# Expert weights laid out over the partitions in rows of 4 KB instead of blocks of 16 KB, in a mixed transformer kernel

## The chip, the cores and the metric

The kernel runs on one core of a Trainium2 chip. The metric is the device time in microseconds of one execution of the whole program, the median of three runs.

## The reference, cut to what matters

The reference sends 256 tokens of width 1024 through two layers (an mLSTM mixer, then a gated linear attention mixer), each followed by a mixture of experts, and then through one attention layer and a convolutional feed-forward layer. All of it is float32. The change touches the mixture of experts alone:

```python
def ec_moe(x, w_router, w_gate, w_up, w_down):
    B, N, _ = x.shape
    cap = CAPACITY_FACTOR * N // N_EXPERTS          # 32 tokens per expert, 16 experts
    aff = jax.nn.softmax(jnp.einsum('bnd,de->bne', x, w_router).astype(jnp.float32), axis=-1)
    gates, idx = lax.top_k(jnp.swapaxes(aff, 1, 2), cap)
    bidx = jnp.arange(B)[:, None, None]
    xin = x[bidx, idx]
    h = jax.nn.silu(jnp.einsum('becd,edf->becf', xin, w_gate)) * jnp.einsum('becd,edf->becf', xin, w_up)
    out = jnp.einsum('becf,efd->becd', h, w_down) * gates[..., None].astype(x.dtype)
    return jnp.zeros_like(x).at[bidx, idx].add(out.astype(x.dtype))
```

Each expert has three matrices of 1024 x 1024 float32, 4 MB each. Two layers of 16 experts make 96 such matrices, 403 MB of the 500 MB that the kernel reads.

## The kernel before, in words

All weights pass through a ring in SBUF of eight slots (SLOTS) of 2 MB, 16 KB in each of the 128 partitions. The tiles have fixed numbers: 0 to 7 for the mLSTM, 8 to 103 for the experts of layer 0 (T_MOE), 104 to 111 for the second mixer, 112 to 207 for the experts of layer 1, and then attention and feed-forward. The SyncE program issues one transfer for each tile in that order. Ahead of each it waits until TensorE has counted up `tile_used` for the tile that was in the slot, eight tiles earlier. TensorE waits for the slot's `landed` semaphore ahead of the first product that reads a tile.

An expert takes six tiles (TPE): two for gate, two for up, two for down, each with half of the matrix rows. In `experts` (L400 to L411) partition p of a half gets four neighbouring rows of the matrix, which are 16 KB in one piece. Row 4p + k of the half is then chunk k of partition p.

TensorE's `moe` works in four groups (g) of four experts (j). `gather` (L846) picks the tokens of the group's experts out of x_tok by products with the 0/1 matrix `sel`; since the weights' rows are 4p + k, it reads x_tok with a step of four columns (x_chunk, L844) as the stationary operand. `up_products` (L864) multiplies the 32 tokens of an expert with a tile: 16 products of a 128 x 32 stationary operand and a 128 x 256 moving operand. They go in sets of four that write four partition quarters of one bank, and quarter q takes every fourth column of the weights (`w[:, k, q::4]`, L871), so that the hidden activations come out in the order that the down matrix wants. After ScalarE and VectorE have made silu(gate) x up, TensorE turns it (L891, L894), multiplies with the two down tiles (L902, 512 columns at a time), and adds the result to the tokens (L912).

In a group's first expert the second half of the gather (`gather(1)`) stands between the first and the second gate tile. Other weights are loaded by `columns` (L393), each piece 2 KB long; the up matrix of the feed-forward (L448) comes in pieces of 1 KB, and its down matrix (L453) in pieces of 4 KB, four of them for each partition, with 512 KB between one and the next in memory.

Of the kernel before, what the change touches and what calls it, by code (L numbers as in the profile page):

```python
# [23 lines left out]
P = 128  # L24
S = 256
TT = S // P
# [16 lines left out]
CAP = 2 * S // E  # L43
EG = P // CAP
# [10 lines left out]
SLOTS = 8  # L55
# [51 lines left out]
def build_in(nc, t, out, ctx):  # L107
# [19 lines left out]
    x_tok_t = sbuf("x_tok", TT * D)  # L127
# [8 lines left out]
    x_tok = x_tok_t[:, :].rearrange("p (t d) -> p t d", t=TT)  # L136
# [64 lines left out]
    hidT = turned_t[:, 0:S].rearrange("p (c n) -> p c n", c=2)  # L201
# [120 lines left out]
    def slot(n):  # L322
        s = n % SLOTS
        return ring[:, s * TILE:(s + 1) * TILE]
# [57 lines left out]
    @block.sync  # L382
    def _(sp):
        def free(n):

            if n >= SLOTS:
                sp.wait_ge(tile_used, n - SLOTS + 1)

        def load(n, src, dst=None):
            free(n)  # L390
            sp.dma_start(slot(n) if dst is None else dst, src).then_inc(landed[n % SLOTS], 16)

        def columns(n, w, first, count):  # L393

            v = w.rearrange("(k p) n -> p k n", p=P)
            for j in range(count):
                load(n + j, v[:, :, first + 512 * j:first + 512 * (j + 1)],
                     slot(n + j).rearrange("p (k n) -> p k n", k=KC))

        def experts(layer):  # L400

            ws = [t[w][layer].rearrange("e (r p k) n -> e r p (k n)", p=P, k=4)
                  for w in ("moe_w_gate", "moe_w_up", "moe_w_down")]
            base = T_MOE[layer]
            with sp.Fori(0, NG) as g:
                for j in range(EG):
                    for c in range(TPE):
                        n = TPE * j + c
                        sp.wait_ge(tile_used, g * (EG * TPE) + (base + n - SLOTS + 1))
                        src = ws[c // 2][bass.ds(g * EG + j, 1), c % 2].rearrange("e p n -> p (e n)")  # L410
                        sp.dma_start(slot(n), src).then_inc(landed[n % SLOTS], 16)  # L411

        for tt in range(TT):
            sp.dma_start(x_tok[:, tt], t["x"][0, tt * P:(tt + 1) * P]).then_inc(x_landed[tt], 16)
            if tt == 0:
                sp.dma_start(consts[:, :], t["const_main"]).then_inc(const_landed, 16)

        w_in = t["mlstm_w_in"][0].rearrange("(k p) n -> p k n", p=P)
        for c, s_ in ((0, first_half_landed), (S, landed[0])):
            sp.dma_start(slot(0).rearrange("p (k n) -> p k n", k=KC)[:, :, c:c + S], w_in[:, :, c:c + S]  # L420
                         ).then_inc(s_, 16)

        sp.dma_start(wgate, w_in[:, :, 3072:3088]).then_inc(small_landed[0], 16)
        sp.dma_start(gate_bias, t["mlstm_gate_b"][0].rearrange("a b (c o) -> (a b c) o", o=1)
                     ).then_inc(small_landed[0], 16)
        sp.dma_start(rel_T, t["rel_bias_2"].rearrange("h b -> b h"), allow_slow_non_contiguous=True
                     ).then_inc(small_landed[1], 16)
        sp.dma_start(dist_hot, t["const_onehot"]).then_inc(small_landed[1], 16)
        columns(T_MLSTM + 1, t["mlstm_w_in"][0], 512, 5)
        columns(T_MLSTM + 6, t["mlstm_w_out"][0], 0, 2)  # L430
        experts(0)

        columns(T_GLA, t["gla_w_in"][0], 2 * H * DK, 1)
        columns(T_GLA + 1, t["gla_w_in"][0], 0, 2)
        columns(T_GLA + 3, t["gla_w_in"][0], 2 * H * DK + 512, 3)
        columns(T_GLA + 6, t["gla_w_out"][0], 0, 2)
        experts(1)
        columns(T_QKV, t["w_qkv_2"][0], 2 * D, 1)
        columns(T_QKV + 1, t["w_qkv_2"][0], 0, 4)
        columns(T_QKV + 5, t["w_qkv_2"][0], 2 * D + 512, 1)  # L440
        columns(T_WO, t["w_o_2"][0], 0, 2)
        up = t["w_up_2"][0].rearrange("(k p) (h n) -> p k h n", p=P, h=2)
        for i in range(UPT):
            n = T_UP + i
            free(n)
            dst = slot(n).rearrange("p (k h n) -> p k h n", k=KC, h=2)
            for h in range(2):
                sp.dma_start(dst[:, :, h, :], up[:, :, h, S * i:S * (i + 1)]).then_inc(landed[n % SLOTS], 16)  # L448
        down = t["w_down_2"][0].rearrange("(k p) n -> p k n", p=P)
        for i in range(N_DOWN):  # L450
            n = T_DOWN + i
            k = min(4, FB - 4 * i)
            load(n, down[:, 4 * i:4 * i + k, :], slot(n)[:, 0:k * D].rearrange("p (k n) -> p k n", k=k))  # L453
# [121 lines left out]
    def _(pe):  # L575
        mm = nc.tensor.matmul
# [234 lines left out]
        def moe(layer, use):  # L811
# [28 lines left out]
            last.then_inc(slotsT_done, 1)  # L840
            pe.wait_ge(sel_ready, 2 * layer + 1)
            base, n0, m0 = T_MOE[layer], E * layer, NG * layer

            x_chunk = x_tok_t[:, :].rearrange("p (t r n k) -> p t r k n", t=TT, r=2, k=4)  # L844
            with pe.Fori(0, NG) as g:
                def gather(half):  # L846

                    for k in range(4 * half, 4 * half + 4):
                        for tt in range(TT):
                            last = mm(PS[half][:, (k % 4) * P:(k % 4 + 1) * P], x_chunk[:, tt, k // 4, k % 4, :],  # L850
                                      sel[:, tt, bass.ts(g, P)], start=(tt == 0), stop=(tt == TT - 1))
                    last.then_inc(xin_done, 1)

                gather(0)
                for j in range(EG):
# [8 lines left out]
                    def up_products(c, r, bank):  # L864

                        w = tile(c + r)
                        for k in range(4):
                            for q in range(4):
                                last = mm(bank[q * CAP:(q + 1) * CAP, 0:S],  # L869
                                          xinT[:, 4 * r + k, j * CAP:(j + 1) * CAP],  # L870
                                          w[:, k, q::4],  # L871
                                          start=(r == 0 and k == 0), stop=(r == 1 and k == 3),
                                          skip_group_check=True)
                        last.then_inc(tile_used, 1)
# [22 lines left out]
                    for r in range(2):  # L897
                        w = tile(4 + r)
                        for i in range(2):
                            for k in range(4):  # L900

                                last = mm(PS[i][k * CAP:(k + 1) * CAP, :],  # L902
                                          hidT[:, r, k * CAP:(k + 1) * CAP],
                                          w[:, k, i * 512:(i + 1) * 512],
                                          start=(r == 0), stop=(r == 1), skip_group_check=True)
                        last.then_inc(tile_used, 1)
# [802 lines left out]
```

## Time and profile before

| quantity | value |
|---|---|
| median of three runs | 1728.66 us (1728.19 to 1730.81) |
| the profiled execution's own time | 1730.81 us |
| its span in the profile | 1729.0 us |
| TensorE matmul busy | 1550.6 us (90%) |
| VectorE, ScalarE, GpSimd busy | 288.1, 230.8, 68.6 us |
| moved by the DMA engines | 500.58 MB, mean 290 GB/s |
| mean granted TensorE clock | 0.974 |

The span is what the rows are measured in, from the first to the last instruction. Matmuls are pipelined, and their ends are modelled, so 90% does not say that TensorE is the limit all the time. A "packet" is one piece that a DMA engine moves; the counts of packets by size tell how a transfer was cut up.

### The profile page before, as it was taken

The numbers are of one execution on the slowest core, as the hardware profiler recorded it, in microseconds if no ns is written. First come the engines' busy times: TensorE is split into PE (matmuls) and PEld (weight loads), VectorE is DVE, ScalarE is ACT, GpSimd is POOL, SyncE is SP. The second block draws the span as 40 slices with busy tenths as digits, with TensorE's granted clock in tenths as the row PEclk, the third lists the DMA queues.
The fourth block names the chain that finished last, engine by engine and source line by source line (L and its number), as shares of the span: only waits on it lengthen the run. The fifth ranks groups of instructions, "written<-read, shape, count | busy, mean of one in ns | idle before, by whom it ended". The sixth has DMA issues, their size and how long they took to land.

```text
span 1729.0 us, 20117 instructions
## 1 busy us (share of the span) xinstructions
PE 1550.6 (90%) x8647; PEld 788.7 (46%) x8647; DVE 288.1 (17%) x685; ACT 230.8 (13%) x430; POOL 68.6 (4%) x86
## 2 busy tenths in 40 slices
PE   6999799998988978998799898988987999999997
PEld 5554423423223225665433433323224855788843
DVE  0134300000000002354400000000003022222211
ACT  1022101001001000341110100001001022121200
POOL 1000100000000000161100000000000000000000
PEclk9999899999999999999899999999998999999999
DMA  9813499999999999312499999999999630444200
GB/s 321 310 65 122 160 428 427 430 427 429 430 427 429 430 417 362 146 50 90 167 392 428 428 429 428 429 429 427 430 425 384 228 117 5 146 146 146 74 0 24
DMA packets 84751, 500.58 MB, mean 290 GB/s; under 512 B 6092, under 2 KB 30784, under 8 KB 60128
## 3 DMA queue, kind: packets, MB, share of 16 engines
q1 hardware_dynamic: 81520, 489.05, 69.6%
q0 software_dynamic: 3184, 10.87, 1.8%
q8 instruction: 34, 0.56, 0.1%
q14 instruction: 13, 0.11, 0.0%
HBM read 498.83 MB, written 1.07 MB: 289 GB/s over the span
## 4 chain that ended last, share of the span: by engine, by line
PE 73%; DMA 18%; DVE 5%; ACT 2%; issue 1%; POOL 0%; SPq 0%; DVEq 0%; ACTq 0%
PE bank L869 19%; DMA weight_ring<-in_moe_w_down 12%; PE bank L988 9%; PE bank L617 7%; DMA weight_ring<-in_moe_w_up 5%; PE bank L656 5%; PE bank L912 5%; PE bank L902 5%; PE bank L634 4%; PE bank L1020 4%; PE bank L850 4%; PE bank L622 2%; PE bank L798 1%; DVE phase_room L1597 1%; PE bank L924 1%
## 5 line engine op out<-in xcount | busy, mean ns | idle before, releaser
L869 PE MATMUL bank<-weight_ring,phase_room 128*32 128x256 f32 x4096 | 474.5, 632 | 22.7 <-DMA weight_ring<-in_moe_w_up 9.6
L869 PEld LDWEIGHTS bank<-weight_ring,phase_room 128*32 128x32 f32 x4096 | 147.5, 127 | 332.8 <-issue 310.0
L902 PE MATMUL bank<-weight_ring,phase_room 128*32 128x512 f32 x1024 | 125.2, 624 | 46.0 <-ACT phase_room L1200 25.1
L988 PE MATMUL bank<-xT,weight_ring 128*128 128x256 f32 (+1 forms) x768 | 153.2, 362 | 1.6 <-DVE xT L1290 0.9
L912 PE MATMUL bank<-phase_room 128*128 128x512 f32 x256 | 119.8, 612 | 31.8 <-DVE phase_room L1597 31.8
L988 PEld LDWEIGHTS bank<-xT,weight_ring 128*128 128x128 f32 x768 | 136.0, 190 | 18.6 <-ACT xT L1049 2.1
L617 PE MATMUL bank<-xT,weight_ring 128*128 128x256 f32 x512 | 115.8, 389 | 5.0 <-DMA weight_ring<-in_mlstm_w_in 4.4
L617 PEld LDWEIGHTS bank<-xT,weight_ring 128*128 128x128 f32 x512 | 99.8, 196 | 21.7 <-issue 6.0
L1594 DVE TENSOR_TENSOR phase_room<-phase_room,bank 128x256 f32<-128x256 f32 x32 | 13.5, 421 | 536.5 <-PE bank L869 536.5
L912 PEld LDWEIGHTS bank<-phase_room 128*128 128x128 f32 x256 | 46.9, 193 | 110.9 <-ACT phase_room L1202 63.5
L634 PE MATMUL bank<-weight_ring,xT 128*128 128x512 f32 x192 | 90.6, 623 | 2.4 <-ACT phase_room L1066 0.9
L656 PE MATMUL bank<-weight_ring,xT 128*128 128x512 f32 x192 | 83.7, 594 | 3.7 <-DVE xT L1290 1.8
L902 PEld LDWEIGHTS bank<-weight_ring,phase_room 128*32 128x32 f32 x1024 | 29.8, 112 | 116.3 <-issue 57.3
L1020 PE MATMUL bank<-weight_ring,phase_room 128*128 128x512 f32 x176 | 75.7, 592 | 0.0
L850 PEld LDWEIGHTS bank<-phase_room,x_tok 128*128 128x128 f32 x256 | 61.4, 328 | 11.0 <-issue 10.3
L850 PE MATMUL bank<-phase_room,x_tok 128*128 x256 | 62.6, 398 | 1.6 <-DVE phase_room L1571 1.6
L634 PEld LDWEIGHTS bank<-weight_ring,xT 128*128 128x128 f32 x192 | 37.9, 202 | 45.5 <-issue 42.6
L656 PEld LDWEIGHTS bank<-weight_ring,xT 128*128 128x128 f32 x192 | 36.1, 190 | 48.4 <-issue 43.5
L1665 DVE SCALAR_TENSOR_TENSOR phase_room<-bank,phase_room 128x255 f32<-128x255 f32 (+1 forms) x88 | 36.4, 475 | 109.8 <-ACT phase_room L1257 109.4
L1597 DVE COPY phase_room<-bank 128x512 f32<-128x512 f32 x32 | 22.1, 691 | 192.0 <-PE bank L902 192.0
L1200 ACT ACTIVATE phase_room<-bank 128x512 f32<-128x512 f32 x32 | 19.1, 597 | 254.2 <-PE bank L894 254.2
L1020 PEld LDWEIGHTS bank<-weight_ring,phase_room 128*128 128x128 f32 x176 | 33.4, 190 | 41.7 <-issue 41.6
(226 smaller groups left out, 954.2 us busy)
## 6 DMA issues: line engine op xcount, KB each, us to landing
weight_ring<-in_moe_w_gate SPq DMA_DIRECT2D x64, 2048.0 KB, 29.2
weight_ring<-in_moe_w_up SPq DMA_DIRECT2D x64, 2048.0 KB, 25.7
weight_ring<-in_moe_w_down SPq DMA_DIRECT2D x64, 2048.0 KB, 26.7
weight_ring<-in_w_up SPq DMA_DIRECT2D x22, 1024.0 KB, 7.7
weight_ring<-in_gla_w_in SPq DMA_DIRECT2D x6, 2048.0 KB, 20.6
weight_ring<-in_w_qkv SPq DMA_DIRECT2D x6, 2048.0 KB, 22.7
weight_ring<-in_mlstm_w_in SPq DMA_DIRECT2D x5, 2048.0 KB, 18.9
weight_ring<-in_w_down SPq DMA_DIRECT2D x5, 2048.0 KB, 8.9
```

The costliest lines, as they stand in the source:

```text
L617: last = mm(PS[b0 + c // 2][:, (c % 2) * S:(c % 2 + 1) * S], w[:, k, c * P:(c + 1) * P], xT[:, k, :], start=(k == 0), stop=(k == KC - 1))
L622: last = mm(PS[b0 + tt][:, :], xT[:, k, tt * P:(tt + 1) * P], w[:, k, :], start=(k == 0), stop=(k == KC - 1))
L634: last = mm(bank[:, :], xT[:, k, tt * P:(tt + 1) * P], w[:, k, :], start=(k == 0), stop=(k == KC - 1), skip_group_check=True)
L656: last = mm(PS[4 + 2 * tt + j][:, :], xT[:, k, tt * P:(tt + 1) * P], w[:, k, :], start=(k == 0), stop=(k == KC - 1))
L850: last = mm(PS[half][:, (k % 4) * P:(k % 4 + 1) * P], x_chunk[:, tt, k // 4, k % 4, :], sel[:, tt, bass.ts(g, P)], start=(tt == 0), stop=( ...
L869: last = mm(bank[q * CAP:(q + 1) * CAP, 0:S], xinT[:, 4 * r + k, j * CAP:(j + 1) * CAP], w[:, k, q::4], start=(r == 0 and k == 0), stop=(r ...
L902: last = mm(PS[i][k * CAP:(k + 1) * CAP, :], hidT[:, r, k * CAP:(k + 1) * CAP], w[:, k, i * 512:(i + 1) * 512], start=(r == 0), stop=(r == ...
L912: last = mm(PS[4 + 2 * tt + i][:, :], selT[:, tt * P:(tt + 1) * P], exp_t[:, i * 512:(i + 1) * 512], start=False, stop=True, skip_group_ch ...
L988: last = mm(PS[bank_pair + c // 2][:, at + tokens.start:at + tokens.stop], w[:, k, c * P:(c + 1) * P], xT[:, k, tokens], start=(k == 0), s ...
L1020: last = mm(PS[4 + 2 * tt + j][:, :], ffh[:, k, tt * P:(tt + 1) * P], w[:, k - 4 * i, j * 512:(j + 1) * 512], start=(k == 0), stop=(k == F ...
L1597: v.tensor_copy(exp_t[:, 512:1024], PS[1][:, :]).then_inc(exp_dve, 1)
L1665: last = v.scalar_tensor_tensor(dst, u, conv_cols[:, 2 - back, n:n + 1], dst, ALU.mult, ALU.add)
```

## The change

The rows of a half matrix are spread the other way: row 128k + p of the half goes to chunk k of partition p. One partition's share is now four rows of 4 KB, 128 rows apart in the matrix. With this the hidden dimension is in its natural order, so the gather reads 128 neighbouring columns of x_tok, the gate and up products read 256 neighbouring columns of the weights, and the down product picks its piece of `hidT` by the row block kk that the tile's chunk belongs to. Number, size and order of transfers, of products and of waits stay as they were.

```diff
-            ws = [t[w][layer].rearrange("e (r p k) n -> e r p (k n)", p=P, k=4)
+            ws = [t[w][layer].rearrange("e (r k p) n -> e r p k n", p=P, k=4)
                   for w in ("moe_w_gate", "moe_w_up", "moe_w_down")]
...
-                        src = ws[c // 2][bass.ds(g * EG + j, 1), c % 2].rearrange("e p n -> p (e n)")
-                        sp.dma_start(slot(n), src).then_inc(landed[n % SLOTS], 16)
+                        sp.dma_start(slot(n).rearrange("p (k n) -> p k n", k=4),
+                                     ws[c // 2][bass.ds(g * EG + j, 1), c % 2].rearrange("e p k n -> p (e k) n")
+                                     ).then_inc(landed[n % SLOTS], 16)
...
-            x_chunk = x_tok_t[:, :].rearrange("p (t r n k) -> p t r k n", t=TT, r=2, k=4)
...
-                            last = mm(PS[half][:, (k % 4) * P:(k % 4 + 1) * P], x_chunk[:, tt, k // 4, k % 4, :],
+                            last = mm(PS[half][:, (k % 4) * P:(k % 4 + 1) * P], x_tok[:, tt, k * P:(k + 1) * P],
                                       sel[:, tt, bass.ts(g, P)], start=(tt == 0), stop=(tt == TT - 1))
...
-                                          w[:, k, q::4],
+                                          w[:, k, q * S:(q + 1) * S],
...
+                                kk = 4 * r + k
                                 last = mm(PS[i][k * CAP:(k + 1) * CAP, :],
-                                          hidT[:, r, k * CAP:(k + 1) * CAP],
+                                          hidT[:, kk % 2, (kk // 2) * CAP:(kk // 2 + 1) * CAP],
                                           w[:, k, i * 512:(i + 1) * 512],
```

## Rows read from the trace of the kernel before

**Rows 1.** The page's second part: 40 equal slices of the span.
```profile
DMA  9813499999999999312499999999999630444200
GB/s 321 310 65 122 160 428 427 430 427 429 430 427 429 430 417 362 146 50 90 167 392 428 428 429 428 429 429 427 430 425 384 228 117 5 146 146 146 74 0 24
```

**Rows 2.** Busy time by stretch; the last three columns are PE clock, DMA share, GB/s.
```profile
377.00:648.00 271.00, 231.41 (x1653) 82.72 (x1653) 16.30 (x40) 23.00 (x36) 0.00 (x0) 0.99 1.01 427
...
1033.00:1304.00 271.00, 234.38 (x1652) 84.80 (x1651) 16.22 (x40) 23.00 (x36) 0.00 (x0) 0.97 1.01 427
```

**Rows 3.** TensorE's timeline near the end of layer 0; in brackets the idle time before.
```profile
612.85 1.92 PE L902 MATMUL bank<-weight_ring,phase_room 128*32 128x512 f32 x16 [2.24 <-DMA weight_ring<-in_moe_w_down]
...
642.22 3.42 PE L902 MATMUL bank<-weight_ring,phase_room 128*32 128x512 f32 x16 [2.32 <-DMA weight_ring<-in_moe_w_down]
```

**Rows 4.** DMA traffic from 240 to 560 us (experts, pieces of 16 KB).
```profile
DMA packets 9404, 137.02 MB, mean 428 GB/s; under 512 B 1040, under 2 KB 1040, under 8 KB 1040
```

**Rows 5.** The chain of waits, both mixtures of experts: start us, us, what.
```profile
194.79 4.01 PE bank L850 x16
...
221.03 3.69 PE bank L902 x32
...
229.34 14.66 PE bank L869 x128
...
254.02 14.76 PE bank L869 x123
...
377.06 30.19 DMA weight_ring<-in_moe_w_down
...
642.22 3.45 PE bank L902 x16
...
1298.04 3.56 PE bank L902 x16
```

**Rows 6.** DMA traffic from 645 to 680 us (pieces of 2 KB).
```profile
DMA packets 6717, 13.54 MB, mean 387 GB/s; under 512 B 104, under 2 KB 104, under 8 KB 6717
```

**Rows 7.** DMA traffic from 1348 to 1354 us (pieces of 1 KB).
```profile
DMA packets 2059, 2.09 MB, mean 349 GB/s; under 512 B 32, under 2 KB 2058, under 8 KB 2058
```

**Rows 8.** DMA queue of SyncE, 720 to 850 us (lone expert tiles): packets, MB, share.
```profile
q1 hardware_dynamic: 720, 10.49, 21.5%
```

**Rows 9.** DMA traffic from 1550 to 1630 us (lone tiles of L453, 4 KB pieces).
```profile
GB/s 209 8 0 0 90 377 422 160 0 0 0 100 389 418 150 0 0 0 131 395 420 102 0 0 0 178 403 406 70 0 0 0 229 295 0 0 0 0 0 8
...
q1 hardware_dynamic: 2506, 9.87, 33.8%
```

**Rows 10.** DMA traffic in 40 slices of 200 to 216 us.
```profile
GB/s 0 0 41 0 0 0 0 0 0 0 0 451 123 123 369 451 369 492 451 369 492 410 410 492 246 0 0 0 0 0 0 0 410 123 123 328 246 614 328 369
```

**Rows 11.** SyncE's transfers by line: duration on its queue, ns min/median/max.
```profile
L391 SPq DMA_DIRECT2D weight_ring<-in_gla_w_in x6: 389/5293/22456, 610.7 to 654.6; - x6
...
L411 SPq DMA_DIRECT2D weight_ring<-in_moe_w_up x64: 332/333/333, 68.0 to 1256.2; - x64
```

**Rows 12.** Groups of PE and PEld by shape, whole span: busy us, mean ns.
```profile
L988 PE MATMUL bank<-xT,weight_ring 128*128 128x128 f32 x128 | 14.8, 276 | 1.6 <-DVE xT L1290 0.9 <-ACT xT L1049 0.7
...
L850 PEld LDWEIGHTS bank<-phase_room,x_tok 128*128 128x128 f32 x256 | 61.4, 328 | 11.0 <-issue 10.3
L912 PEld LDWEIGHTS bank<-phase_room 128*128 128x128 f32 x256 | 46.9, 193 | 110.9 <-ACT phase_room L1202 63.5 <-issue 47.3
```

**Rows 13.** TensorE's timeline, the router: weight loads of two sets of four products.
```profile
183.14 0.23 PEld L817 LDWEIGHTS bank<-xT,router 128*32 128x32 f32 x4 [0.20 <-issue]
183.57 0.23 PEld L817 LDWEIGHTS bank<-xT,router 128*32 128x32 f32 x4 [0.20 <-issue]
```

**Rows 14.** The same at L869, in the first gate tile of layer 0.
```profile
200.09 0.15 PEld L869 LDWEIGHTS bank<-weight_ring,phase_room 128*32 128x32 f32 x4 [0.28 <-issue]
200.54 0.15 PEld L869 LDWEIGHTS bank<-weight_ring,phase_room 128*32 128x32 f32 x4 [0.30 <-issue]
```

**Rows 15.** The feed-forward's down tiles, from issue to landing.
```profile
DMA to landing us min/median/max: 5.0/8.4/9.1
```

## The prediction

> **What bounds the kernel now.** I read the 40 slices of the page first [rows 1]. TensorE is busy for 90% of the span, but the DMA row is at nine tenths, with a level 427 to 430 GB/s, in two long blocks: slices 5 to 14 and 20 to 29. These are the two mixtures of experts. A flat rate over 200 us, with an engine that is also busy, asks which of the two the other waits for.
>
> The table of stretches answers it [rows 2]: in 377 to 648 us and in 1033 to 1304 us the DMA share is full, while TensorE is busy for 231.4 and 234.4 of 271 us. The timeline of TensorE gives the reason in small [rows 3]: ahead of each tile it sits idle until that tile lands. The same wait, for the second down tile of an expert, ends at 612.85 and at 642.22 us: 29.37 us for six tiles, 4.90 us for a tile. An expert's tile is 2.097 MB, and at the stage's 428 GB/s [rows 4] that is 4.90 us too. So late in each mixture a tile is worth what the transfer takes, and nothing else.
>
> Early in it that is hidden. The chain of waits [rows 5] shows one expert for each 24.68 us (229.34 to 254.02) on TensorE, against 6 x 4.90 = 29.4 us on the DMA engines. TensorE begins with eight tiles in the ring, 39 us of transfer, and uses up 4.7 us of that lead with each expert; the first large DMA piece stands in the chain at 377.06 us. The transfers ran without a pause all that time, so the end of the stage is already set by when they began. The stage ends when the last of its tiles lands, at 642.2 us and at 1298.0 us [rows 5].
>
> The stages between the mixtures are TensorE, VectorE and ScalarE work with the DMA engines idle for much of the time [rows 1].
>
> **The transfers.** Their number, bytes, order and waits stay; the cut changes. A tile is 128 pieces of 16 KB now, eight for each of the 16 DMA engines: 9404 packets less 1040 small ones carry 137.02 MB [rows 4], 16.4 KB each. It becomes 512 pieces of 4 KB, 32 for each engine. No row shows such pieces in a full stream. Two neighbours do: pieces of 2 KB at 387 GB/s [rows 6] and of 1 KB at 349 GB/s [rows 7]. In time for a tile: 16 KB 4.900 us, 2 KB 5.419 us, 1 KB 6.009 us. For each engine that is 8, 64 and 128 pieces, so an additional piece costs (5.419 - 4.900) / 56 = 9.3 ns and (6.009 - 4.900) / 120 = 9.2 ns. The two agree, so a fixed cost for each piece describes all three. Twenty-four more pieces cost 24 x 9.25 = 0.222 us: 5.122 us for a tile, 409 GB/s.
>
> The bounds: above, 2 KB's whole cost, 0.519 us, which pieces twice as long can't well exceed. Below, lone transfers, which start and drain and so measure the stream poorly. Expert tiles by themselves occupied engines for 0.215 x 130 x 16 = 447 us for 10.49 MB, 42.6 us for a MB [rows 8]; the feed-forward's down tiles, cut in 4 KB just as the new ones, for 0.338 x 80 x 16 = 433 us for 9.87 MB, 43.8 us for a MB [rows 9]. That is 2.8%, 0.137 us for a tile. I take 0.222, since it comes from full streams, which is what the stage is.
>
> The Trainium skill (DMA: Bandwidth & Descriptors, section on the iDMA fabric) gives 408.7 GB/s for a lone stream of HBM reads in 4 KiB rows; no row of this trace shows that case. By that figure a tile would take 5.131 us, an estimate, and the sum of the transfers would be 40.2 us.
>
> How many tiles pay? Eight of 96 are loaded in the stage before, with the engines idle. In the 200 to 216 us strip [rows 10] the first refill runs alone from about 204.4 to 210 us and is followed by a hole until 212.8 us, so its transfer has slack. The other 87 run end to end: (642.2 - 212.8) / 4.90 = 87.6. So 87 x 0.222 = 19.3 us for a layer, 38.6 us for both. The eight tiles for the next stage that follow are cut as before and shift with the rest.
>
> **Issue on SyncE.** A transfer of expert weights holds SyncE for 0.33 us. With 1024 pieces for a tile, SyncE was held 5.3 us, up to 22.5 us, at `gla_w_in` [rows 11]: its queue was full of pieces. With 512 for a tile the hold can come again, but it means that pieces are waiting, and in that stretch the engines went on at 387 GB/s [rows 6]. Nothing urgent is queued behind on SyncE; all it does is refill the ring. I count nothing. If instead this hold, 5.29 us for a tile, were to pace the tiles, it would cost 0.39 us for each: a rival below.
>
> **The gather.** Its stationary operand has a step of 16 bytes now. The weight loads take 328 ns, against 193 ns for the contiguous ones of L912 [rows 12], and 16 products take 4.01 us, 250 ns each [rows 5]. Contiguous 128 x 128 operands with 128 columns moving take 14.8 / 128 = 116 ns each at L988 [rows 12]: 16 would take 1.85 us. I take 2.1 us, for start and end, so about 1.9 us less for each half; the bounds are 0 and 2.15 us. Of 16 halves only the first two of a layer lie on the path: `gather(0)` stands ahead of the first gate tile and `gather(1)` ahead of the second, and the full stream starts when the second is released, just ahead of 212.8 us. The first refill has 2.8 us of idle engines behind it [rows 10], so it can move up to the earlier release of the second without getting in its way, or nearly: the second's transfer would go from 212.8 to 212.8 - 3.8 = 209.0 us, and the first refill would end at 210 - 1.9 = 208.1. So -3.8 us, of which I count -3.6 us, for a layer: -7.2 us. All other halves come while TensorE is ahead or is waiting for tiles; if that cover were gone, they would bring 12 x 1.9 = 23 us.
>
> **The gate and up products.** L869's moving operand goes from a step of 16 bytes to none. A product takes 14.66 / 128 = 114.5 ns, and one of L902, contiguous and with twice the columns, 3.69 / 32 = 115 ns [rows 5]. That suggests that the step costs half the time. But the router's L817 has L869's very shape (128 x 32 stationary, 256 columns, quarters of one bank) with a contiguous moving operand, and its sets of four follow at 183.57 - 183.14 = 0.43 us [rows 13], against 200.54 - 200.09 = 0.45 us at L869 [rows 14]. I go by the like shape: some 4% less. Either way it is hidden: TensorE already waits for tiles, and only the first two tiles of a layer count, 0.4 us. If the time did halve, these two would release 1.9 us earlier each: 3.8 us for a layer.
>
> The Trainium skill (SBUF — State Buffer, section "Door 1: The DMA port swizzle", its note on cachelines) says that accesses that each cross into a new 16-byte line pay a penalty, which a step of four float32 does. For the gather the rows agree (328 against 193 ns); for L869 the rule would make the halving likelier, and the sum 7.6 us smaller.
>
> **The down products.** Another 32-column piece of `hidT`, of the same shape, made before the same wait: 0, unless the copy of the second half had been late, which the single copy (L1200) excludes.
>
> **The sum.** The change makes +38.6 - 7.2 = +31.4 us. The profiled execution has 1729.0 us of span and 1730.8 us of its own: 1760.4 of span, 1762.2 own. That execution lies 2.1 us over the median of the runs, which is 1728.7 us; for the median the sum is 1728.7 + 31.4 = 1760 us.
>
> **Rivals.**
> (a) Pieces of 4 KB stream as fast as pieces of 16 KB, and only the gather's gain is left: -7.2 us, 1721.5 us, faster. For it: single slices of the down tiles reach 418 to 422 GB/s [rows 9]. Against: the fixed cost in [rows 4, 6, 7] and the 2.8% above. It decides when a tile's added time is below 7.2 / 174 = 0.041 us; from there to 0.06 us is no change. 0.05 for faster, 0.02 for within 0.2% (3.5 us, about what a measurement of this kernel can tell from no change).
> (b) The stream costs what lone tiles show: 174 x 0.137 - 7.2 = +16.6 us, 1745 us. 0.08.
> (c) The step was the cost of L869: 7.6 us less than the forecast, 1753 us. Against it: [rows 13]. 0.05.
> (d) The queue of pieces paces the stream at SyncE's 5.29 us: 174 x 0.39 - 7.2 = +61 us, 1789 us. Against it: that number is itself near the 5.42 us of a 2 KB tile, an effect of the drain and not its cause. 0.03.
> (e) The distance of 512 KB between a partition's pieces slows the reads. The same layout is in the feed-forward's down tiles. The slowest of these took 9.1 us from issue to landing [rows 15]; if all went at that pace, 174 x 4.2 = +731 us, 2460 us. Against it: 403 to 422 GB/s in their slices [rows 9]. 0.01. The Trainium skill (DMA: Bandwidth & Descriptors, section "Latency and other measured facts") reports 207 GB/s for copies between HBM tensors with a row pitch of 512 KiB; by the slices above the trace disagrees for this layout.
> (f) TensorE waits longer at each tile, its clock falls more often, and the last products of a layer run slow. After the last tile of layer 0, L902 took 3.42 us in place of 1.92 [rows 3]. With the products behind it (L912) at half speed too, some 3 us more for a layer: 1766 us. 0.03.
> The forecast itself: 0.73.
>
> **Range and chances.** 1744 to 1772 us holds the forecast, (b), (c) and (f), with no gain from the gather at the upper end (1768) and some added. The forecast's own range is 1755 to 1767. Faster 0.05, within 0.2% 0.02, slower 0.93.
>
> **What would show it.** Expert stretches at 405 to 413 GB/s, with packets of 4 KB; 30.7 us from tile wait to tile wait over six tiles; last landings some 16 us (layer 0) and 31 us (layer 1) later; 16 gather products in about 2.1 us with weight loads near 190 ns; L869 at 107 to 115 ns each; the other stages as long as now. I would be wrong if the expert stretches stayed at 420 GB/s or more, or if the DMA engines paused within them.

## The result, and the profile after

| | before | after |
|---|---|---|
| median of four runs | 1728.43 us (1727.12 to 1730.81) | 1755.39 us (1753.12 to 1757.90) |
| ratio, 95% interval | | 1.0163 [1.0142, 1.0184] |
| span of the profiled execution | 1729.0 us | 1753.0 us |
| TensorE matmul busy | 1550.6 us | 1359.6 us |
| mean granted TensorE clock | 0.974 | 0.926 |

The change makes the kernel 27 us slower, while TensorE is busy for 191 us less. Over all 23 runs of the changed kernel on record the median is 1757.45 us (1750.09 to 1763.15); the interval of the ratio is +25 to +32 us. The page's strips of the kernel after, 40 equal slices:

```profile
PE   7999776566656668998776667566667999999997
...
PEclk9999899999889988999898888888888999999999
DMA  9813699999999999312599999999999730443200
GB/s 325 304 57 120 242 409 409 410 410 410 410 410 410 410 407 388 144 57 96 199 406 409 409 410 410 410 410 410 410 410 387 246 131 13 144 144 144 73 0 24
...
DMA packets 158479, 500.58 MB, mean 286 GB/s; under 512 B 6092, under 2 KB 30784, under 8 KB 158432
```

The two long blocks of full DMA stream in [rows 1] are there as before, at 409 to 410 GB/s in place of 427 to 430, and practically every packet is now under 8 KB. The stretches of [rows 2], in the kernel after:

```profile
377.00:648.00 271.00, 170.15 (x1588) 71.49 (x1592) 14.76 (x37) 19.93 (x32) 0.00 (x0) 0.90 1.03 410
1033.00:1304.00 271.00, 176.30 (x1580) 71.24 (x1580) 15.19 (x38) 20.51 (x33) 0.00 (x0) 0.86 1.03 410
```

TensorE was busy for 231 and 234 us of these 271 us and is busy for 170 and 176 us now. DMA is full, as it was. The DMA traffic from 240 to 560 us, which answers to [rows 4]:

```profile
DMA packets 32974, 131.02 MB, mean 409 GB/s; under 512 B 994, under 2 KB 994, under 8 KB 32971
```

TensorE's timeline in the kernel after (start us, us, what, in brackets the idle time before), for [rows 3, 5]:

```profile
194.68 2.05 PE L848 MATMUL bank<-phase_room,x_tok 128*128 x16 [0.78 <-DVE phase_room L1570]
197.59 1.93 PE L867 MATMUL bank<-weight_ring,phase_room 128*32 128x256 f32 x32 [0.86 <-ACT phase_room L1192]
199.45 2.05 PE L848 MATMUL bank<-phase_room,x_tok 128*128 x16
202.29 5.39 PE L867 MATMUL bank<-weight_ring,phase_room 128*32 128x256 f32 x96 [0.78 <-DVE phase_room L1590]
...
625.03 3.27 PE L901 MATMUL bank<-weight_ring,phase_room 128*32 128x512 f32 x16 [3.20 <-DMA weight_ring<-in_moe_w_down]
...
640.48 1.93 PE L867 MATMUL bank<-weight_ring,phase_room 128*32 128x256 f32 x32 [3.28 <-DMA weight_ring<-in_moe_w_up]
645.51 3.28 PE L867 MATMUL bank<-weight_ring,phase_room 128*32 128x256 f32 x32 [3.09 <-DMA weight_ring<-in_moe_w_up]
...
655.76 3.28 PE L901 MATMUL bank<-weight_ring,phase_room 128*32 128x512 f32 x16 [3.12 <-DMA weight_ring<-in_moe_w_down]
```

(L848, L867 and L901 are the lines of gather, gate and up products, and down products now.) From one wait for the second down tile to the next it is 655.76 - 625.03 = 30.73 us for six tiles, 5.12 us for a tile, against 29.37 us in [rows 3]. A half of the gather takes 2.05 us in place of 4.01, and the first gate tile 1.93 us in place of 3.80.

The measure for everything below is the length of an expert stage, from the start of its first gather product to the end of the wait for its last tile. Before, it is 642.22 - 194.79 = 447.4 us in layer 0; after, 655.76 - 194.68 = 461.1 us. In layer 1 it is 447.3 and 461.3 us. The two stages together are 27.7 us longer, which is the change of the medians, 27.0 us, within their spread. The rest of the span took 834 us in the profiled execution before and 831 us after.

The groups of the two lines (busy us, mean ns of one, idle before it), for [rows 12, 14]. First the gate and up products of the kernel before (L869), then both lines of the kernel after:

```profile
L869 PE MATMUL bank<-weight_ring,phase_room 128*32 128x256 f32 x4096 | 474.5, 632 | 22.7 <-DMA weight_ring<-in_moe_w_up 9.6 <-ACT phase_room L1193 6.9 <-DVE phase_room L1591 6.3
...
L867 PE MATMUL bank<-weight_ring,phase_room 128*32 128x256 f32 x4096 | 279.1, 422 | 164.4 <-DMA weight_ring<-in_moe_w_up 143.9 <-DMA weight_ring<-in_moe_w_gate 7.4 <-ACT phase_room L1192 6.9
...
L848 PEld LDWEIGHTS bank<-phase_room,x_tok 128*128 128x128 f32 x256 | 30.3, 192 | 7.9 <-issue 7.9
```

The gather's weight loads went from 328 to 192 ns, as the prediction had it. The gate and up products went from 474.5 us to 279.1 us, which it did not have: it counted on some 4%. (The group's mean of 422 ns is not the distance from one product to the next: 279.1 us for 4096 products are 68 ns for each.)

### The profile page after: what moved, and what is told of

Read it like the earlier page. It is cut to its first block, busy times and chain, and to the rows that moved or that the text cites. A ratio compares the mean times of both kernels' runs of the same rounds, so it can differ in the third digit from the quotient of the medians.

```text
span 1753.0 us, 20117 instructions
## 1 busy us (share of the span) xinstructions
PE 1359.6 (78%) x8647; PEld 747.6 (43%) x8647; DVE 288.3 (16%) x685; ACT 230.8 (13%) x430; POOL 68.7 (4%) x86
## 4 chain that ended last, share of the span: by engine, by line
PE 53%; DMA 39%; DVE 4%; ACT 2%; issue 1%; SPq 1%; POOL 0%; DVEq 0%; ACTq 0%
DMA weight_ring<-in_moe_w_down 38%; PE bank L987 9%; PE bank L617 6%; PE bank L901 6%; PE bank L656 5%; PE bank L634 4%; PE bank L1019 4%; PE bank L911 4%; PE bank L622 2%; PE bank L867 2%; PE bank L798 1%; DVE phase_room L1596 1%; SPq L409 1%; PE bank L923 1%; DMA weight_ring<-in_mlstm_w_in 1%
## 5 line engine op out<-in xcount | busy, mean ns | idle before, releaser
L867 PE MATMUL bank<-weight_ring,phase_room 128*32 128x256 f32 x4096 | 279.1, 422 | 164.4 <-DMA weight_ring<-in_moe_w_up 143.9
L867 PEld LDWEIGHTS bank<-weight_ring,phase_room 128*32 128x32 f32 x4096 | 135.6, 119 | 303.4 <-DMA weight_ring<-in_moe_w_up 111.9
L901 PE MATMUL bank<-weight_ring,phase_room 128*32 128x512 f32 x1024 | 163.6, 773 | 121.7 <-DMA weight_ring<-in_moe_w_down 109.8
L901 PEld LDWEIGHTS bank<-weight_ring,phase_room 128*32 128x32 f32 x1024 | 33.7, 127 | 210.2 <-DMA weight_ring<-in_moe_w_down 121.4
L1593 DVE TENSOR_TENSOR phase_room<-phase_room,bank 128x256 f32<-128x256 f32 x32 | 13.5, 421 | 497.6 <-PE bank L867 497.6
L634 PE MATMUL bank<-weight_ring,xT 128*128 128x512 f32 x192 | 89.9, 619 | 2.4 <-ACT phase_room L1065 0.9
L656 PE MATMUL bank<-weight_ring,xT 128*128 128x512 f32 x192 | 83.7, 595 | 3.7 <-DVE xT L1289 1.8
L1199 ACT ACTIVATE phase_room<-bank 128x512 f32<-128x512 f32 x32 | 19.1, 597 | 309.8 <-PE bank L892 309.8
L1201 ACT ACTIVATE phase_room<-bank 128x512 f32<-128x512 f32 x32 | 19.1, 597 | 264.5 <-PE bank L901 264.5
L622 PE MATMUL bank<-weight_ring,xT 128*128 128x512 f32 x96 | 41.6, 593 | 0.0
```

Source lines behind the costliest of these rows:

```text
L622: last = mm(PS[b0 + tt][:, :], xT[:, k, tt * P:(tt + 1) * P], w[:, k, :], start=(k == 0), stop=(k == KC - 1))
L634: last = mm(bank[:, :], xT[:, k, tt * P:(tt + 1) * P], w[:, k, :], start=(k == 0), stop=(k == KC - 1), skip_group_check=True)
L656: last = mm(PS[4 + 2 * tt + j][:, :], xT[:, k, tt * P:(tt + 1) * P], w[:, k, :], start=(k == 0), stop=(k == KC - 1))
L867: last = mm(bank[q * CAP:(q + 1) * CAP, 0:S], xinT[:, 4 * r + k, j * CAP:(j + 1) * CAP], w[:, k, q * S:(q + 1) * S], start=(r == 0 and k = ...
L901: last = mm(PS[i][k * CAP:(k + 1) * CAP, :], hidT[:, kk % 2, (kk // 2) * CAP:(kk // 2 + 1) * CAP], w[:, k, i * 512:(i + 1) * 512], start=( ...
L1199: f(turned_t, PS[2][:, :], ACT.Copy).then_inc(turned_copied, 1)
```

## The experiments

Each was timed against the kernel before on the same chip; a difference in us is that of the two medians in the table. In e1, e2, e3, e4 and e6 the parts no longer fit together, so their output is not the reference's; that of the others is. "Stage" is the length just defined, in the two layers of the profiled execution.

| kernel | median, us | before, us | ratio, 95% interval | stage, us |
|---|---|---|---|---|
| before | | | | 447.4, 447.3 |
| after | 1755.39 | 1728.43 | 1.0163 [1.0142, 1.0184] | 461.1, 461.3 |
| e1_cut_only | 1763.76 | 1729.49 | 1.0205 [1.0180, 1.0229] | 466.7, 466.8 |
| e2_reads_only | 1716.02 | 1729.49 | 0.9915 [0.9890, 0.9939] | 441.6, 441.3 |
| e3_gather_only | 1719.96 | 1729.49 | 0.9941 [0.9920, 0.9963] | 443.5, 443.5 |
| e4_gate_up_only | 1722.74 | 1729.49 | 0.9959 [0.9941, 0.9976] | 443.3, 443.7 |
| e5_pieces_8k | 1729.57 | 1730.57 | 0.9997 [0.9982, 1.0012] | 447.1, 449.4 |
| e6_pieces_2k | 1805.98 | 1730.57 | 1.0433 [1.0411, 1.0456] | 486.0, 486.6 |
| e8_filler | 1767.47 | 1730.57 | 1.0204 [1.0183, 1.0225] | 466.1, 466.8 |
| e9_x_copy | 1723.15 | 1730.57 | 0.9946 [0.9928, 0.9965] | 443.4, 443.3 |
| e10_pairs_and_copy | 1716.80 | 1729.30 | 0.9926 [0.9908, 0.9944] | 441.0, 441.3 |
| e11_pairs | 1721.81 | 1729.30 | 0.9958 [0.9942, 0.9973] | 443.3, 443.8 |

### The change taken apart

**The cut of the transfers alone.** The kernel before with the changed `experts`, and nothing of TensorE's side:

```diff
-            ws = [t[w][layer].rearrange("e (r p k) n -> e r p (k n)", p=P, k=4)
+            ws = [t[w][layer].rearrange("e (r k p) n -> e r p k n", p=P, k=4)
...
-                        src = ws[c // 2][bass.ds(g * EG + j, 1), c % 2].rearrange("e p n -> p (e n)")
-                        sp.dma_start(slot(n), src).then_inc(landed[n % SLOTS], 16)
+                        sp.dma_start(slot(n).rearrange("p (k n) -> p k n", k=4),
+                                     ws[c // 2][bass.ds(g * EG + j, 1), c % 2].rearrange("e p k n -> p (e k) n")
+                                     ).then_inc(landed[n % SLOTS], 16)
```

> The kernel before with only the transfers changed: 512 pieces of 4 KB for a tile, gather and products as before. Every weight row stands in another place than the products take it for, so the output is not the reference's; the work and the waits are. Theory (start and stream): a tile takes 0.222 us more in a full stream, 87 tiles of a layer pay, and the stream starts when it did, so +38.6 us: 1767 us, with landings at +19.3 and +38.6 us, and TensorE's clock as high as in the kernel before. Rival (a cheaper piece): if the 27 us measured for the whole change were 7.2 us of gather gain and 34 us of stream, this comes out at 1762 to 1763 us.

Measured: +34.3 us, with an interval of 31 to 40 us that holds both 38.6 and the rival's 34. The stages decide: 466.7 and 466.8 us, +19.3 and +19.5, where 87 tiles at 0.222 us are 19.3. In layer 0 the stage runs from the first of these products to the second:

```profile
191.88 4.00 PE L851 MATMUL bank<-phase_room,x_tok 128*128 x16 [0.78 <-DVE phase_room L1572]
...
658.59 1.92 PE L903 MATMUL bank<-weight_ring,phase_room 128*32 128x512 f32 x16 [2.77 <-DMA weight_ring<-in_moe_w_down]
```

So the price of a piece was right, and the missing 4 us of the total lie outside the stages. In the profiled execution it is 7.7 us (827 us of rest in place of 834), and 5.9 of them are in the stage between the two mixtures: 202.6 us at a granted clock of 0.97, against 208.5 us at 0.93 in the kernel before. The last section shows that this stage goes with its clock in every run.

**The reads alone.** The changed kernel with the old form of the two lines above.

> The changed kernel with the old transfers of 16 KB: contiguous gather and contiguous gate and up products alone. The output is not the reference's, for the same reason. Theory: only the release of the first two tiles of a layer counts. The first comes 3.9 us earlier, the second 7.7 us, but the second refill can't start before the first is through, at about 206.1 in place of 212.8 us: -6.7 us for a layer, 1715 us, perhaps 1 to 3 us more from a lower TensorE clock. Rival (halved products don't matter, only the gather's 7.2 us): 1721 us. Rival (TensorE's speed counts in all of the stage): the products' 195 us of busy time would show as tens of us, 1700 us or less.

Measured: -13.5 us, stages 5.8 and 6.0 us shorter. The expected 6.7 was a little high, the total right. Its groups show where the 211 us that these products saved went (474.5 to 263.3 us): into waiting for tiles, 115.2 us behind the up tiles alone, where it was 9.6 us before.

```profile
L866 PE MATMUL bank<-weight_ring,phase_room 128*32 128x256 f32 x4096 | 263.3, 407 | 135.1 <-DMA weight_ring<-in_moe_w_up 115.2 <-ACT phase_room L1191 6.9 <-DMA weight_ring<-in_moe_w_gate 6.7
```

The cut alone and the reads alone add up: +19.3 - 5.9 = +13.4 us for a layer, and the change as a whole made +13.7 and +14.0.

**Gather alone, gate and up alone.** Each is one line of the kernel before:

```diff
-                            last = mm(PS[half][:, (k % 4) * P:(k % 4 + 1) * P], x_chunk[:, tt, k // 4, k % 4, :],
+                            last = mm(PS[half][:, (k % 4) * P:(k % 4 + 1) * P], x_tok[:, tt, k * P:(k + 1) * P],
```

> The kernel before with only the gather reading neighbouring columns; the columns are other ones than the weights' rows need, so the output is not the reference's. Theory: each half of the gather is 1.9 us shorter, the second refill starts at 208.9 in place of 212.8 us: -7.8 us, 1720.6 us. If the gather were not on the path: 1728 us.

```diff
-                                          w[:, k, q::4],
+                                          w[:, k, q * S:(q + 1) * S],
```

> The kernel before with only the gate and up products reading 256 neighbouring columns; the hidden activations come in another order than the down matrix needs, so the output is not the reference's. Theory (the step of 16 bytes was half of the products' time): 55 ns for each in place of 114.5, each of the first two tiles released 1.9 us earlier, -7.6 us, 1720.8 us; with the next run less than the sum of both in the run that has both, since the first refill then fills the gap. What the prediction had: 4% off the products, -0.8 us, 1727.6 us.

Measured: -9.5 us (-14 to -6) and -6.8 us (-10 to -4); stages 4.0 and 3.8 us shorter with the gather, 4.1 and 3.6 us with the products. Each is on the path with some 3.9 us, and the two together bring 5.9, not 7.8. The reason stands in the DMA traffic of 200 to 216 us, in 40 slices, to be held against [rows 10]. First the cut alone, where TensorE reads as before:

```profile
GB/s 0 0 0 0 164 61 143 328 410 420 399 369 389 451 410 430 430 389 379 72 0 0 0 0 0 123 82 72 297 379 451 410 399 420 410 430 399 451 420 410
```

A refill, then a hole of five slices (2 us), then the stream. The reads alone:

```profile
GB/s 451 123 164 328 246 532 492 287 532 451 328 492 451 287 451 328 287 492 410 287 532 328 410 532 369 328 614 328 369 614 205 492 573 205 492 614 164 532 533 205
```

There is no hole left. Once the second tile is released before the first refill is through, a still earlier release of it gives nothing.

### The price of a piece

**Pieces of 8 KB**, with reads of every second column. The view of the slot in the transfer is changed to match (not shown here):

```diff
-            ws = [t[w][layer].rearrange("e (r k p) n -> e r p k n", p=P, k=4)
+            ws = [t[w][layer].rearrange("e (r a p b) n -> e r p a (b n)", p=P, a=2, b=2)
...
+            x_pair = x_tok_t[:, :].rearrange("p (t a n b) -> p t a b n", t=TT, a=4, b=2)
...
-                            last = mm(PS[half][:, (k % 4) * P:(k % 4 + 1) * P], x_tok[:, tt, k * P:(k + 1) * P],
+                            last = mm(PS[half][:, (k % 4) * P:(k % 4 + 1) * P], x_pair[:, tt, k // 2, k % 2, :],
...
-                                          w[:, k, q * S:(q + 1) * S],
+                                          w[:, k, q * S:(q + 1) * S].rearrange("p (n b) -> p b n", b=2),
```

> The change in a middle form: partition p takes rows 256a + 2p and 256a + 2p + 1 of a half, so a tile is 256 pieces of 8 KB, and gather and gate and up products read every second column (a step of 8 bytes). The output is the reference's. Theory: 8 more pieces for each engine and tile at 9.25 ns are 0.074 us for a tile, +6.4 us for a layer, 422 GB/s in the stream. If a step of 8 bytes costs the products nothing, the stage starts its stream some 5.9 us earlier, as in the run with the contiguous reads and the old transfers: +0.5 us for a layer, about 1730 us. If it costs all that a step of 16 bytes does: 1742 us. The time of a gate or up product (55 ns contiguous, 114.5 ns at 16 bytes) tells which.

Measured: -1.0 us, interval -3.1 to +2.1, no change; 422 GB/s. The gate and up products:

```profile
L868 PE MATMUL bank<-weight_ring,phase_room 128*32 128x256 f32 x4096 | 283.9, 427 | 133.1 <-DMA weight_ring<-in_moe_w_up 111.7 <-DMA weight_ring<-in_moe_w_gate 8.2 <-ACT phase_room L1193 6.9
```

The DMA traffic of 240 to 560 us:

```profile
DMA packets 17501, 134.95 MB, mean 422 GB/s; under 512 B 1030, under 2 KB 1030, under 8 KB 1030
```

Where 96 products follow each other at the start of a layer, they take 5.66 us, against 5.39 in the kernel after (above):

```profile
856.44 5.66 PE L868 MATMUL bank<-weight_ring,phase_room 128*32 128x256 f32 x96 [0.78 <-DVE phase_room L1591]
```

So a step of 8 bytes costs the products a twentieth; in the totals (283.9 against 279.1 us) this can't be told from what the clock does, as the same contiguous products took 263.3 us in the run with the reads alone. A step of 16 bytes cost 474.5 us in all. The stage was 447.1 us in layer 0, as expected, and 449.4 in layer 1, 1.6 more than the sum; that stays open.

**Pieces of 2 KB**:

```diff
-            ws = [t[w][layer].rearrange("e (r k p) n -> e r p k n", p=P, k=4)
+            ws = [t[w][layer].rearrange("e (k p) (c n) -> e c p k n", p=P, c=2)
...
-                        sp.dma_start(slot(n).rearrange("p (k n) -> p k n", k=4),
+                        sp.dma_start(slot(n).rearrange("p (k n) -> p k n", k=KC),
```

> The changed kernel with expert tiles of 512 columns by 1024 rows, as the other weights are cut: 1024 pieces of 2 KB for a tile. The products take them as the changed kernel's, so the output is not the reference's. Theory (a fixed cost for each piece, whatever the stage): 5.42 us for a tile, 387 GB/s, 87 x 0.519 - 5.9 = +39.3 us for a layer, 1729 + 79 = 1808 us. Rival (TensorE's reads and the experts' register-addressed transfers make the stream differ from the other weights'): another rate than 387 GB/s.

Measured: +75.4 us (71 to 79), stages 486.0 and 486.6 us against an expected 447.4 + 39.3 = 486.7. The DMA traffic of 240 to 560 us:

```profile
DMA packets 61355, 123.76 MB, mean 387 GB/s; under 512 B 944, under 2 KB 944, under 8 KB 61352
```

So a fixed cost of 9.25 ns for each piece holds from 2 KB to 16 KB: 422, 409 and 387 GB/s were measured at 8, 4 and 2 KB in the same stage. For 1 KB there are only the 6 us of another stage in [rows 7].

### Filling TensorE's waits

```diff
+                        if r == 0 and c + j > 0:
+                            for k in range(4):
+                                for q in range(4):
+                                    mm(bank[q * CAP:(q + 1) * CAP, 0:S], xinT[:, k, j * CAP:(j + 1) * CAP],
+                                       x_tok[:, 0, q * S:(q + 1) * S], start=True, stop=True,
+                                       skip_group_check=True)
                         w = tile(c + r)
```

> The changed kernel with 16 more products ahead of the first gate tile (not in the first expert of a group) and ahead of the first up tile, written where the real ones start over, so the output is the reference's. They fill TensorE's wait for the tile. Theory: the stages of the experts keep their length (461 us from the first gather to the last tile), since the stream sets it; the granted clock is nearer that of the kernel before (0.97 in place of 0.93); the time is the changed kernel's, 1755 us, less at most 1 us at the end of each layer, where L901 took 3.3 us in place of 1.9. Rival (the lower clock is what costs or spreads several us): 1748 to 1751 us, and runs that agree more closely than 1750 to 1763.

Measured: +36.9 us against the kernel before, where the changed kernel has +27.0: about 10 us slower than it, which neither theory had expected, and the clock was no higher (0.923 against 0.926). So it says nothing on the clock. It was a bad probe: the longer loop body brought 98 packets of instructions (34 before and after), and TensorE sat idle without a visible reason for 65.7 us ahead of the gather at the head of the loop (7.9 us in the changed kernel). The DMA queue of instructions in this kernel (packets, MB, share):

```profile
q8 instruction: 98, 1.61, 0.4%
```

The idle time ahead of the gather's products (us, times):

```profile
  issue: 65.7, 28
```

The stages were 5.0 and 5.5 us longer than the changed kernel's. That the instruction packets delay one of the DMA engines, and with it each tile, could explain this; it was not tried, and the cause stays open.

### Versions that keep the pieces of 16 KB

**A copy of x_tok.** VectorE writes the tokens' columns in the order of the weights' rows while it waits for the router, and the gather reads the copy:

```diff
+            for tt in range(TT):
+                dve.wait_ge(tokens_ready, tokens_count(use, tt))
+                for r in range(2):
+                    last = v.tensor_copy(x_rows_t[:, (2 * tt + r) * 512:(2 * tt + r + 1) * 512].rearrange("p (k n) -> p k n", k=4),
+                                         x_tok[:, tt, r * 512:(r + 1) * 512].rearrange("p (n k) -> p k n", k=4))
+            last.then_inc(x_copied, 1)
...
+            pe.wait_ge(x_copied, layer + 1)
...
-                            last = mm(PS[half][:, (k % 4) * P:(k % 4 + 1) * P], x_chunk[:, tt, k // 4, k % 4, :],
+                            last = mm(PS[half][:, (k % 4) * P:(k % 4 + 1) * P], x_rows[:, tt, k, :],
```

> The kernel before, transfers of 16 KB and strided gate and up products as they were, with the gather alone made contiguous in a way that keeps the output: VectorE writes a copy of x_tok with its columns in the order of the weights' rows, in the 3.6 us in which it waits for the router (four copies of about 0.65 us). Theory: the stage is 3.9 us shorter, as with the gather alone: 447.4 to 443.5 us in each layer, -7.8 us, about 1721 us. Rival: the copies are slower with their step than 0.9 us each and hold up the router's row maximum, which is on the path; then part of it is lost, 1723 to 1728 us.

Measured: -7.4 us, stages 443.4 and 443.3 us, as the theory had it.

**Neighbouring pairs.** 8 bytes were nearly free as a step, so the gate and up products of the kernel before need not read one float of each 16 bytes either:

```diff
-                                          w[:, k, q::4],
+                                          w[:, k, (q // 2) * 512:(q // 2 + 1) * 512].rearrange("p (n a b) -> p a n b", a=2, b=2)[:, q % 2],
...
-                        last = turn(PS[2][:, c * P:(c + 1) * P], hid[:, c * P:(c + 1) * P], ident)
+                        last = turn(PS[2][:, c * P:(c + 1) * P], hid[:, c::2], ident)
...
-                                          hidT[:, r, k * CAP:(k + 1) * CAP],
+                                          hidT[:, k % 2, (2 * r + k // 2) * CAP:(2 * r + k // 2 + 1) * CAP],
```

> Transfers of 16 KB as before, the gather from the permuted copy, and gate and up products that read their 256 columns in neighbouring pairs: quarter q = (h, a) takes columns 512h + 4n + 2a + b, two floats, then a step of 16 bytes; the turn of the hidden activations takes every second column, and the down product picks hidT by k % 2 and 2r + k // 2. The output is the reference's. Theory (what costs is a read of one float out of each 16 bytes, and the stream needs 16 KB pieces): products at 55 to 60 ns, both gains at the start as in the run with the contiguous reads and old transfers, the stage 441.5 us in place of 447.4, -12 us, about 1718 us: faster than both kernels. Rival (any step of 16 bytes costs, pairs or not): products stay at 114 ns, only the copy's gain is left, 1723 us.

> The same without the copy of x_tok: the strided gather of the kernel before, gate and up products in pairs. The output is the reference's. Theory: as the run with only the gate and up products contiguous, the stage 4.0 us shorter, 1722 us, products at 55 to 60 ns. Rival: products at 114 ns and 1730 us, no change.

Measured: -12.5 us with both, -7.5 us with the pairs alone; stages 441 and 443.5 us. The gate and up products in the kernel with pairs and copy, as a group and 96 of them in a row:

```profile
L871 PE MATMUL bank<-weight_ring,phase_room 128*32 128x256 f32 x4096 | 276.3, 418 | 128.8 <-DMA weight_ring<-in_moe_w_up 108.0 <-DMA weight_ring<-in_moe_w_gate 7.4 <-ACT phase_room L1195 6.9
...
852.17 5.64 PE L871 MATMUL bank<-weight_ring,phase_room 128*32 128x256 f32 x96 [0.78 <-DVE phase_room L1599]
```

VectorE's timeline in it, the four copies and its next instruction, which waits for the router:

```profile
182.45 2.22 DVE L1553 COPY phase_room<-x_tok 128x512 f32<-128x512 f32 x4
186.13 0.19 DVE L1558 TENSOR_REDUCE small<-bank 128x2 f32<-128x32 f32 x1 [1.46 <-PE bank L825]
```

The copies leave 1.46 us of the wait. This kernel is the fastest of those with the reference's output, 0.7% under the one before and some 39 us under the changed one. With 441.0 and 441.3 us its stages are as short as with the change's contiguous reads and the old transfers (441.6 and 441.3 us): it has the gain of the reads without the price of the pieces.

## Why the prediction was right, and which step was wrong

**The bound: right.** The expert stages wait for tiles; TensorE lost 191 us of work and the stages grew.

**The price of the transfers: right.** 0.222 us for a tile was worked out from 2 KB and 1 KB pieces in other stages. 409 GB/s and 30.73 us for six tiles (0.227 us more for a tile) were measured, and with the cut alone +19.3 and +19.5 us for a layer. The estimate from the Trainium skill's 408.7 GB/s (DMA: Bandwidth & Descriptors, section on the iDMA fabric) was as good: by it the transfers would cost 40.2 us, and the stages show 38.8; this case's stream ran at 409 GB/s. Rival (b), the price by lone tiles, falls with that, and (a) too. The 2.8% of the lone tiles were too low against 4.5% in the stream; that start and drain, which are in them, hide a part is likely and was not tested.

**Tiles that pay: right**, as far as can be told: the stages' 19.4 us by the price of a tile is 86 (at 0.227 us) to 87 (at 0.222).

**Issue on SyncE: right.** The transfers in the kernel after, by their hold on SyncE's queue (ns, min/median/max), for [rows 11]:

```profile
L409 SPq DMA_DIRECT2D weight_ring<-in_moe_w_up x64: 372/4783/10238, 67.9 to 1287.5; - x64
```

4.8 us in place of 0.33, with the DMA engines full all the while. The median hold is shorter than the 5.12 us of a tile, so it does not set the pace. (d) falls.

**The gather: right** in its time (2.05 us for a half, 2.1 predicted), in its place, and nearly in its worth: 3.9 us for a layer where 3.6 were counted.

**The gate and up products: wrong.** "I go by the like shape: some 4% less" was the step. They take 55 ns in place of 114.5, as the chain of waits of the kernel after has them (7.09 us for 128):

```profile
883.87 7.09 PE bank L867 x128
```

The like shape, the router's L817, was read at another clock. The table of stretches, for the kernel before, from 182.5 to 185 us and from 199.5 to 202 us:

```profile
199.50:202.00 2.50, 2.35 (x24) 0.85 (x28) 0.00 (x0) 0.00 (x0) 0.00 (x0) 1.00 0.02 7
182.50:185.00 2.50, 1.94 (x16) 0.68 (x16) 0.14 (x1) 0.27 (x1) 2.21 (x5) 0.50 0.61 185
```

The granted clock is 1.00 at L869 and 0.50 at L817: [rows 13] are 0.43 us at 1.2 GHz, [rows 14] 0.45 us at 2.4 GHz. At 2.4 GHz the router's set would have shown about 0.22 us (an estimate: half of 0.43), and the step's cost with it. L902, which the prediction set aside, was the right neighbour: the granted clock of its 32 products from 221.0 us on is 1.00 too, and with twice the columns it took the same 115 ns. So the mechanism of rival (c) is what happened. Its size was not: it gave 3.8 us more for a layer, and the two kinds of read together brought 5.9 us, 2.0 more than the gather alone, because the first refill then fills the hole. The note on cachelines in the Trainium skill (SBUF — State Buffer, section "Door 1: The DMA port swizzle") wants at least two accesses in each 16-byte line. The runs agree with that: 279 us at no step, 284 at 8 bytes, 276 for neighbouring pairs with a step of 16, and 474.5 for single floats with a step of 16. They do not agree with the four float32 that the same note gives as a free stride, and the measurement decides.

**The sum.** +38.6 - 7.2 = +31.4 was predicted; the stages show +38.8 - 11.8 = +27.0, of which the change itself shows 27.7, and the medians differ by 27.0 us. 1760 was 4.6 us too high, and the term that was mis-sized is the earlier start: 7.2 us counted, 11.8 measured. 1755.39 lies at the lower edge of the forecast's own range of 1755 to 1767 us, between (c)'s 1753 and the forecast's 1760, and (c) had been given 0.05. That the number held although a mechanism was missed is in part luck: only the first two tiles of a layer count, and the two gains overlap. The last landings came 13.5 us (layer 0) and 24.1 us (layer 1) later, not 16 and 31: the earlier start is in both, and in the second also 3.5 us by which the stage between the layers was shorter at a higher clock (0.95 against 0.93). L867 does not take the 107 to 115 ns that the prediction asked for.

**(e) and (f).** The stream at 409 GB/s excludes (e). The 207 GB/s that the prediction takes from the Trainium skill beside it are for rows of neighbouring partitions 512 KiB apart; here these are 4 KB apart, and the 512 KB lie between the pieces of one partition, so the two don't contradict each other. The clock did fall (0.974 to 0.926), and L901 after the last tile of a layer takes 3.28 us; but it took 3.42 before as well [rows 3], so the ends of the layers did not get longer. The reads alone had a clock of 0.923 too, and were 13.5 us faster than the kernel before. What a fuller TensorE would change in this the filler could not tell.

## What to carry to other kernels

Where a stage waits for a full DMA stream, a layout is first of all a cut into pieces: count the pieces for each engine and price them by full streams of other pieces in the same trace. In such a stage, work saved on the compute engine is worth only what it does ahead of the stream's start, and that only until the first refill covers the hole. Before two durations are held against each other, look up the granted clock of both stretches.

## What the runs showed of the hardware that was not expected

- A moving operand of float32 read one in each 16 bytes made products of four column groups take 114.5 ns in place of 55; read in neighbouring pairs, or every second one, it cost a twentieth (96 products 5.64 and 5.66 us, 5.39 contiguous). For the gather's stationary operand the weight load took 328 ns at that step, 192 contiguous.
- The stage between the two mixtures, from the wait for the last tile of layer 0 to the first gather of layer 1, took 202.6 to 209.1 us in the twelve profiled executions, and its length goes with its granted clock: 202.6 us at 0.97 (the cut alone), 203.9 and 204.0 at 0.96, 205.1 to 205.3 at 0.95, 206.0 and 207.1 at 0.94, 208.5 to 209.1 at 0.93 (the kernel before among them). This moves a span by 6 us with no part in the change. So a difference of 4 us is found in the stage's own length or in medians of many runs, not in two spans.
